# Hybrid decoder trunk, four layers on eight cores: cache loads behind the last weight chunk, value projections ahead of the late key pieces, and an attention product behind an output segment

### What does this kernel compute?

```python
for l in range(DEPTH):                                   # DEPTH = 4, D_MODEL = 2048
    q, k, v, g_a, b_g, u, g_c = split_projection(xp, w_in[l])      # u = c_gate * h_conv
    o_att = prompt_window_attention(q, k, v, sinks[l])             # window 128, ALiBi, sinks
    cy, c_state = causal_conv(u, conv_w[l], zeros)                 # 3 taps
    xp = combine(xp, o_att, b_g * cy, g_a, g_c, w_out[l], ln_g[l], ln_b[l])
    q, k, v, g_a, b_g, u, g_c = split_projection(xs, w_in[l])
    o_att, k_buf, v_buf = sample_window_attention(q, k, v, cache_k[l], cache_v[l], sinks[l])
    cy, c_state = causal_conv(u, conv_w[l], state_conv[l])
    xs = combine(xs, o_att, b_g * cy, g_a, g_c, w_out[l], ln_g[l], ln_b[l])

def combine(x, o_att, o_conv, g_att, g_conv, w_out, ln_g, ln_b):
    mix = concat([o_att * silu(g_att), o_conv * silu(g_conv)])
    return layer_norm(DEEPNORM_ALPHA * x + mix @ w_out, ln_g, ln_b)
```

### What does the change do?

Four things move. The PV item of the last group but one, in layers 0 to 2, goes from the last projection of the layer to the place behind the first segment of the output projection, and the M and PV of the last group each move one segment on. In layers 1 to 3 the second halves of the values (chunk V1) come directly behind the first halves, for blocks l to 9 ahead of the key pieces (K, 0, 2) and (K, 1, 2), where before they came last, behind KT. The staging of the new key and value rows moves from the tanh buffers `zr` to free parts of `scrA`, with the waits for their stores moved from the first tanh to CC. The loads of `sk` and `sv` are issued only when `wlate` has landed.

```diff
@@ mixed_order
-            if i == n - 1 and k == len(mine) - 1:
+            if l == DEPTH - 1 and i == n - 1 and k == len(mine) - 1:
                 order.append(("PV", i - 1) + groups[i - 1])
 ...
-    return order + output_order(l, [[("M", n - 1) + groups[n - 1]], [("PV", n - 1) + groups[n - 1]]])
+    tail = [[("M", n - 1) + groups[n - 1]], [("PV", n - 1) + groups[n - 1]]]
+    return order + output_order(l, tail if l == DEPTH - 1 else [[("PV", n - 2) + groups[n - 2]]] + tail)
@@ layer_order
         out += [("K", 0, 0), ("K", 0, 1), ("K", 1, 0), ("LC", last, l - 1), ("K", 1, 1)]
-        out += [("V", blk, 0) for blk in range(l, NPB - 2)] + [("K", 0, 2), ("K", 1, 2), ("V", NPB - 2, 0)]
+        out += [("V", blk, half) for half in range(2) for blk in range(l, NPB - 2)]
+        out += [("K", 0, 2), ("K", 1, 2), ("V", NPB - 2, 0), ("V", NPB - 2, 1)]
         out += [("K", kc2, p) for kc2 in range(2) for p in range(3, np_k)]
         out += [("V", NPB - 1, 0), ("V", NPB - 1, 1), ("VS", 0, 0), ("VS", 0, 1), ("KT", 0, 0)]
-        out += [("V", blk, 1) for blk in range(l, NPB - 1)]
     out += [("VS", 0, 0), ("VS", 0, 1), ("SC", 0, 0)] if l == 0 else [("SC", 0, 0)]
@@ build_program
-        newst = [(bufB..., bufB...)] + [(zr[0][0:NS, 0:256], zr[1][0:NS, 0:256])] * (DEPTH - 1)
+        newst = [(bufB..., bufB...)] + [(scrA[0:NS, 288:544], scrA[0:NS, 544:800])] * (DEPTH - 1)
-        kvst = [bufB...] + [scr[:, 2 * SCRW + 3 * ZRW - 512:2 * SCRW + 3 * ZRW]] * (DEPTH - 1)
+        kvst = [bufB...] + [scrA[:, 800:1312]] * (DEPTH - 1)
@@ scalar, G and CG
-                        elif l > 0 and zi < 2:
-                            e.wait_ge("zr_out%d" % zi, zout(l + 1))
-                            e.wait_ge("kv_out", 16 * 2 * l)
-                        elif l > 0:
-                            e.wait_ge("kv_out", 16 * 2 * (l + 1))
@@ scalar, CC
+                        if l > 0:
+                            e.wait_ge("zr_out0", zout(l + 1))
+                            e.wait_ge("zr_out1", zout(l + 1))
+                            e.wait_ge("kv_out", 16 * 2 * (l + 1))
@@ gpsimd
                     h.dma_start(out=SPENT[l].wlate, in_=woutd[l * 16 + LATE_KC]).then_inc(sems["wlate_dma"], 16)
+                    e.wait_ge("wlate_dma", 16 * (l + 1))
                     h.dma_start(out=SPENT[l].sk, in_=ckd[l].rearrange("b s f -> s b f")).then_inc(sems["sk_dma"], 16)
                     h.dma_start(out=SPENT[l].sv, in_=cvd[l].rearrange("b s f -> s b f")).then_inc(sems["sv_dma"], 16)
```

More of the change, by code:

```diff
@@ L447, in build_program @@
         own_stats = scr[:, 2 * D + 132:2 * D + 138]
-        newst = [(bufB[0:NS, 14, 0:512].bitcast(F32), bufB[0:NS, 14, 512:1024].bitcast(F32))] + [(zr[0][0:NS, 0:256], zr[1][0:NS, 0:256])] * (DEPTH - 1)
+        newst = [(bufB[0:NS, 14, 0:512].bitcast(F32), bufB[0:NS, 14, 512:1024].bitcast(F32))] + [(scrA[0:NS, 288:544], scrA[0:NS, 544:800])] * (DEPTH - 1)
         scst = scrB[0:8, 0:1024]
         kst = scrA[:, 0:288].rearrange("p (k t) -> p k t", k=2)
-        kvst = [bufB[:, 15, 0:1024].bitcast(F32)] + [scr[:, 2 * SCRW + 3 * ZRW - 512:2 * SCRW + 3 * ZRW]] * (DEPTH - 1)
+        kvst = [bufB[:, 15, 0:1024].bitcast(F32)] + [scrA[:, 800:1312]] * (DEPTH - 1)
         Sf = sb("Sf", [128, 4, 2, 129], F32)
```

### What did one profiled run look like?

The page is one execution under the profiler, slowest core; times in us unless marked ns, Lnnn a source line. Parts: engine busy times, 40 slices in busy tenths (PEclk is TensorE's granted clock), DMA queues, the critical chain, the costliest instruction groups (busy, mean ns, idle before and its releaser), DMA issues.

```text
span 2488.3 us, 45073 instructions; the slowest of 8 cores (2468.9 to 2488.3 us)
## 1 busy us (share of the span) xinstructions
PE 2435.5 (98%) x16056; PEld 1349.2 (54%) x16056; DVE 1542.7 (62%) x3440; ACT 658.0 (26%) x2133; POOL 158.7 (6%) x292
## 2 busy tenths in 40 slices
PE   5999999999999999999999999999999999999997
PEld 4644444444456555555444655555544666666643
DVE  0366666666772666666587266666668546666587
ACT  0223223321222323232131133323312223333210
POOL 2000000000000000000000000000000000000100
PEclk9999999999999999999999999999999999999999
DMA  9644544447574544545765855555665755555652
GB/s 145 95 80 72 84 73 82 72 85 204 172 199 86 87 76 85 91 76 87 143 191 157 149 84 94 90 96 92 89 179 180 171 109 100 100 99 98 120 205 106
DMA packets 217084, 286.34 MB, mean 115 GB/s; under 512 B 151408, under 2 KB 169968, under 8 KB 206048
## 3 DMA queue, kind: packets, MB, share of 16 engines
q0 software_dynamic: 56064, 151.41, 37.0%
q1 hardware_dynamic: 160064, 131.86, 20.1%
q10 hardware_dynamic: 736, 0.20, 0.0%
HBM read 357.25 MB, written 45.78 MB: 162 GB/s over the span
## 4 chain that ended last, share of the span: by engine, by line
PE 91%; DMA 4%; DVE 3%; issue 1%; POOL 0%; ACT 0%; DVEq 0%; SPq 0%; ACTq 0%; POOLq 0%
PE ps L562 65%; PE ps L663 18%; PE ps L764 3%; PE ps L614 2%; PE ps L595 2%; DMA sb_scr<-lnb 1%; DMA sb_bufA<-xt 1%; DMA sb_bufA<-wout 1%; PE ps L660 1%; DMA sb_bufB<-wout 1%; DVE sb_bufA L1083 0%; DVE sb_scr L1101 0%; DVE sb_PTm L967 0%; DVE sb_bufA L1091 0%; DVE sb_scr L1122 0%
## 5 line engine op out<-in xcount | busy, mean ns | idle before, releaser
L562 PE MATMUL ps<-sb_bufA,sb_wbuf 128*128 128x400 bf16 (+5 forms) x4640 | 849.7, 344 | 0.0
L562 PE MATMUL ps<-sb_bufB,sb_wbuf 128*128 128x432 bf16 (+8 forms) x4864 | 804.1, 327 | 1.8 <-DVE sb_bufA L1188 1.8
L562 PEld LDWEIGHTS ps<-sb_bufA,sb_wbuf 128*128 128x128 bf16 x4640 | 446.1, 98 | 391.1 <-issue 10.3
L562 PEld LDWEIGHTS ps<-sb_bufB,sb_wbuf 128*128 128x128 bf16 x4864 | 466.9, 98 | 328.9 <-issue 11.5
L807 ACT ACTIVATE sb_Sf<-sb_Sf,sb_negm 128x129 f32<-128x129 f32 x608 | 236.9, 392 | 254.2 <-DVE sb_negm L976 253.4
L1261 POOL DMA_DIRECT2D sb_wbuf<-win x199 | 105.8, 532 | 1986.7 <-PE ps L562 1534.3
L663 PE MATMUL ps<-sb_wres,sb_bufB 128*128 128x512 bf16 x960 | 220.5, 379 | 3.7 <-DVE sb_bufA L1050 3.7
L663 PE MATMUL ps<-sb_wres,sb_bufA 128*128 128x512 bf16 x864 | 199.8, 381 | 2.7 <-DVE sb_bufB L1050 2.7
L913 ACT ACTIVATE sb_scr<-ps 128x432 f32<-128x432 f32 (+6 forms) x192 | 97.8, 510 | 298.2 <-PE ps L562 298.0
L1197 DVE TENSOR_TENSOR sb_scr<-sb_scr,ps 128x480 f32<-128x480 f32 (+7 forms) x96 | 55.8, 581 | 179.3 <-PE ps L562 179.2
L1210 DVE SCALAR_TENSOR_TENSOR sb_scr<-sb_scr,ps 128x432 f32<-128x432 f32 (+6 forms) x96 | 55.6, 580 | 172.4 <-ACT sb_scr L913 172.0
(11 more groups left out here) (182 smaller groups left out, 1940.3 us busy)
## 6 DMA issues: line engine op xcount, KB each, us to landing
sb_wbuf<-win POOLq DMA_DIRECT2D x199, 512.0 KB, 5.6
sb_wres<-wout POOLq DMA_DIRECT2D x48, 512.0 KB, 7.8
xres<-sb_bufA SPq DMA_DIRECT2D x20, 1024.0 KB, 5.1
sb_bufB<-xres SPq DMA_DIRECT2D x18, 1024.0 KB, 5.6
sb_bufA<-xin SPq DMA_DIRECT2D x11, 1024.0 KB, 5.0
xres<-sb_bufB SPq DMA_DIRECT2D x10, 1024.0 KB, 5.3
sb_bufA<-xres SPq DMA_DIRECT2D x9, 1024.0 KB, 6.0
y<-sb_bufB SPq DMA_DIRECT2D x8, 1024.0 KB, 3.9
```

The lines of the kernel that those rows point to most:

```text
L562: ins = h.matmul(ps[bank][:, 0:n], lhsT=w[:, kc, :], rhs=hcols(l, kc, s, n), start=(kc == 0), stop=(kc == 15))
```

### How long did it take before?

| | before |
|---|---|
| median of the runs | 2489.43 us (2488.62 to 2499.17) |
| profiled execution, its own time | 2489.82 us |
| its span, slowest core (core 3) | 2488.3 us |
| spans of cores 0 to 7 | 2478.7, 2468.9, 2470.8, 2488.3, 2470.9, 2480.8, 2480.1, 2486.2 us |
| TensorE busy | 2435.5 us (98% of the span) |
| VectorE, ScalarE busy | 62%, 26% |
| wait for the first input at the start | 24.4 us |
| share of TensorE in the chain that ended last | 91% |
| granted TensorE clock, core 3 | 0.995 |
| issue of the V1 load of layer 2 | at 1372.20 us, in the span of core 3 |
| lnb of layer 1, from issue to landing | 11.2 us, from 1232.47 us |

### What did the forecast say?

The prediction took TensorE, busy for 98% of the span, to bound the kernel. About 5 us won less 4 us lost, where layers meet, made it about 1 us faster: 2488.5 us, range 2481 to 2496 us.

### Faster or slower?

The kernel needs nearly the same time, 0.38% more.

The change makes the kernel slower by 0.38%: the ratio to the kernel before is 1.0038, with a 95% interval of 1.0027 to 1.0049. On the median of before, 2489.43 us, this is about 9.5 us. The median of all 21 runs of the changed kernel is 2502.61 us. Ratios leave out runs in which a whole die ran at a lower clock, medians of all runs don't, so ratios are what to compare.

The account below looks back on a forecast made before the run.

Parts of the forecast that it names:

- the sum: The prediction's total for the places where layers meet: 5 us won, 4 us lost, so about 1 us faster.
- The step that failed: Where layers meet: with caches held back, wlate lands and lng and lnb start sooner, then share engines; estimated gain 3 us.
- The step's first half: Where layers meet: with the cache loads held back, wlate lands sooner; given no size of its own.
- The waits for weights: V1 up to 2.6 us late in layer 2, G0 up to 2.6 us in three layers; about 5 us lost.
- What was to be won: Where layers meet: 3 us from residual sums, about 1 us from PV, 1 us from the value halt; about 5 us.
- the 6.4 us: TensorE's waits for residual sums that free output banks, 3.7 + 2.7 us; half, 3 us, was to be won.
- The waits in front of PV: PV moved behind a segment of the output projection was to hide about 1 us more.
- The halt inside the values: Halt of 4.0 us in the first value halves; may stay, move or vanish, counted as 1 us won.
- The rival that I named for the slower side: Caches collide with lnb, doubling 6.4 us; weight waits full in every layer; about 2508 us; slower by over 0.5%, chance 0.07.

### Why was the prediction wrong?

I had predicted 2488.5 us, in a range of 2481 to 2496 us, with 87% on "within 0.5%". The kernel became slower by 0.38%, about 9.5 us: still within half a per cent, but outside the range and on the slower side.

**The main cause, which the sum didn't have.** The loss comes from TensorE's wait for the cache keys (`sk`). In layers 2 and 3 the sample work begins early in the output projection: the transposes of the cache keys stand behind the third segment of the second block. Before the change the keys landed 10.7 us ahead of that on core 6. The wait for `wlate`, the last output chunk, moved their request by some 12 us, and TensorE then waited 4.1 us for them in layer 2 on core 6, 6.9 us a core in both layers together. With that one wait added to the kernel before, it took 1.0035 of the time (1.0022 to 1.0048); with that one wait taken out of the changed kernel it took 1.0002 (0.9985 to 1.0019). The whole change took 1.0038 (1.0027 to 1.0049). With the keys asked for at once and only the cache values held back, no core waited for keys, and the mean span of the cores lay 3.0 us above before and not 10.2 us.

**The step that failed.** I wrote of the cache loads only as traffic: "With the caches held back, `wlate` lands sooner and lng and lnb start sooner, but then share the engines with the caches." I never asked when the caches themselves were needed, although the place is in the order of the items: the sum priced the wait for them at nothing. The step's first half gave next to nothing: from issue to landing `wlate` took 10.9 us in layer 2 before and after, and 11.0 us before against 10.7 us after over all four layers and eight cores. The caches had stood behind it in the same queue and had hardly been in its way. lnb, the bias of the LayerNorm, landed a little sooner in layers 0 and 1 (9.7 us in both, from 10.2 and 10.8 us). The keys themselves paid: asked for together with lng, lnb and the residual tiles of the sync engine's queue, they took 16.8 us on core 6 and not 13.1 us, and 17.4 us and not 12.3 us in the mean of the eight cores.

The Trainium skill, "DMA: Bandwidth & Descriptors", "Queues, rings and completion order", says that a DMA engine goes round between the queue rows that have work for it. The 17.4 us against 12.3 us for the keys agree with that, as far as a landing time can show it. The Trainium skill, "DMA: Bandwidth & Descriptors", "Two DMAs through the same engine are not ordered", says that the descriptors of one queue start in order on an engine. The 10.9 us of `wlate` with and without the two loads behind it agree with that.

**A second missing term: the clock.** I priced waits at their length. Behind the wait of 4.1 us twelve matmuls took 5.08 us and not 2.75 us, at a granted clock of 0.50 (1.2 GHz), so it cost 2.3 us more. Eleven of the 16 waits for keys were followed by such slow matmuls, 3.0 us a core in all. So the keys cost 6.9 + 3.0 = 9.9 us a core. In the profiled executions the mean span grew by 8.6 us, 5.1 us of it busy and 3.5 us idle time. The busy part is the 3.0 us and about 2 us of other short stretches at a lower clock (last section). In the idle part the 6.9 us for keys and 3.1 us more for weights are set against 1.8 us less for the residual sums, 1.3 us less for PV, 1.2 us less of halts inside the values, for which the profile shows no reason, and smaller terms.

**The waits for weights: right in kind, too high.** I had said that the second value chunk (V1) would come up to 2.6 us late in layer 2, and the first gate chunk (G0) up to 2.6 us late in each of three layers, about 5 us in the sum. One reading was slightly off: the eight first value halves take 7.3 us and not 7.1 us (7.31 us for the same 128 matmuls after the change), which takes 0.2 us off the first. Measured: 2.69 us for V1 in layer 2 on core 2, but over the eight cores V1 rose only from 0.3 to 1.1 us and G0 from 0 to 2.3 us, so 3.1 us. With the caches not held back, the rest of the change left no loss that the measurement resolves (1.0002).

**What was to be won: less than the waits suggest.** I had halved the 6.4 us that core 3, the slowest, waited for the residual sums; the mean of the cores is only 2.5 us. It fell to 0.7 us, but 0.8 us of the fall are in layers 2 and 3. There this wait stood 4 to 6 us behind the place of the keys, and it is gone in the changed kernel and in the kernel before with the single cache wait alike. So it is most likely covered by the new wait, and not saved. In layers 0 and 1 it fell from 1.6 to 0.7 us. With the caches not held back it is 1.5 us there, and 1.3 us in the kernel that holds them back in these two layers only, so the gain is 0.9 us at most. The waits in front of PV went from 1.3 us to none (I had said 1 us). The halt inside the values is 1.6 us a core before and 0.4 to 3.2 us in the other kernels, with or without any part of the change; its 4.0 us on core 3 were a matter of that execution.

**The rival that I named for the slower side**, about 2508 us, had the caches collide with lnb and double the waits for the residual sums, and the new weight waits come in full. The former fell, and the latter were 3.1 us a core. It gave the right sign by a mechanism that didn't happen.

**What stays open.** With only the cache values held back the kernel took 1.0023 (1.0005 to 1.0040), and held back in layers 0 and 1 only 1.0019 (1.0005 to 1.0034), though no core waited for a cache. Both lie 2.6 to 3.0 us above before in the mean span, and both still have 3.8 to 4.1 us of waits for weights a core. But so, nearly, has the kernel without any held-back load (3.5 us), and that one lies at 1.0002; the intervals overlap. Whether the last 0.2% is the weights, the late loads or the halted queue isn't settled. Neither the moved PV nor the moved staging was tried alone.

### What carries over to other kernels?

Before a request is delayed, read from the trace when its data land and when the first user comes, in every layer: on core 6, 10.7 us were to spare and 15.4 us were taken (11.7 us by the later request, 3.7 us by the busier moment). It cost TensorE a wait only in the two layers where the user comes early. Taking a load away from behind another one in the same queue made the first one land no sooner in layer 2, and 0.3 us sooner over all layers. And price a new wait of TensorE of about 4 us at its length and 1.3 to 2.6 us more, for the matmuls at the lower clock behind it. Last, a wait that vanishes behind a new one isn't won.

### What did the hardware show that I had not expected?

Loads are slow and uneven where the layers meet. The same 512 KB weight load took 7.9 us in the median and 17.9 us as V1 in one stretch of core 2, and 7.3 us for V1 at the next boundary of the kernel before.

TensorE can halt inside a run of matmuls that wait for no semaphore. The kernel before has such a halt of 4.0 us in the value projections on core 3, the one with the single cache wait 6.0 us on core 1. Such halts stand in every kernel here, where two layers meet, and on changing cores; the DMA share in the 5 us windows around these two is 0.95 to 1.60. What they wait for, no run here shows.

The clock also sagged without any wait. In the changed kernel's profiled execution core 2 was busy all through, and yet (length, then busy us and instructions of PE, PEld, DVE, ACT and POOL, then granted clock, DMA share, GB/s):

```profile
580.00:585.00 5.00, 5.00 (x25) 2.25 (x23) 2.43 (x6) 1.49 (x2) 0.00 (x0) 1.00 1.01 267
585.00:590.00 5.00, 5.00 (x22) 2.05 (x20) 2.92 (x6) 0.00 (x0) 0.00 (x0) 0.83 1.01 311
590.00:595.00 5.00, 5.00 (x22) 2.09 (x21) 5.00 (x9) 2.47 (x4) 0.00 (x0) 0.90 1.16 295
595.00:600.00 5.00, 5.00 (x25) 2.25 (x23) 4.79 (x11) 0.20 (x1) 0.00 (x0) 1.00 1.22 320
```

Core 3, on the same die, has 0.84 and 0.89 in the same windows. Cores 0 and 1 of that die and core 6 of the other have 1.00 throughout. Such stretches of 5 to 10 us came at seven places on die 0 of that execution, at most six of them on one core, at none on die 1, and in none of the profiled executions of the kernel before, the one with the single cache wait and four others. They cost about 2 us of the mean busy time of that execution. How often they come in others, no run here shows: over the 16 runs of the ratio cores 2 and 3 of the changed kernel have a mean clock of 0.992, the cores of die 1 0.994 to 0.995. Die 1 alone, where none was seen, has a mean span 9.3 us above that of the kernel before, so the loss doesn't hang on them.
